# Sample pooling additions moved to GpSimd, sample group maps and gate rows moved to later merge groups

## The edit

The sample's doubling additions are issued by GpSimd, one plan step for each attention step from the first on; their ends stay on VectorE. All of the prompt's chain is done before the sample's attention. A map X now takes the prompt's two tiles; the sample's two tiles are a step XS of their own, before groups 3, 4, 5 and 6. The two halves of the gate row move from before groups 2 and 3 to before groups 4 and 5. The loads tied to them in the plan (the table `loads`) are unchanged. The copy `raw` of the attention's output gets another address.

```diff
-    chain = [s for k in POOLS for s in _chain_plan(*k)]
+    chain = [s for k in POOLS[0:4] for s in _chain_plan(*k)]
...
-COST = {"PB": 2, "PD": 2, "PA": 2, "PC": 2, "MB": 2, "MD": 2, "MA": 2, "MC": 2, "X": 3, "ROW": 8}
+COST = {"PB": 2, "PD": 2, "PA": 2, "PC": 2, "MB": 2, "MD": 2, "MA": 2, "MC": 2, "X": 2, "XS": 1, "ROW": 8}
...
     for oc in range(1, 8):
-        if oc in (2, 3):
-            dense.append(("ROW", oc - 2))
+        if oc in (4, 5):
+            dense.append(("ROW", oc - 4))
+        if oc in (3, 4, 5, 6):
+            dense.append(("XS", oc - 3))
         for t in range(2):
             dense += [s for m in "BDAC" for s in pieces(m, oc, t)]
...
+    schain = [s for k in POOLS[4:8] for s in _chain_plan(*k)]
     for i, s in enumerate(steps):
         out.append(("AS", s))
         out += chain[:2]
         chain = chain[2:]
+        if not chain:
+            out += schain[:1]
+            schain = schain[1:]
         while dense and spent < total * (i + 1) / len(steps):
             spent += COST[dense[0][0]]
             out.append(dense.pop(0))
...
-    raw = sb("raw", [128, 2, 257], F32, W + 57472)
+    raw = sb("raw", [128, 2, 576], F32, H0 + 16384 + 4 * 2304 + 1824)
...
+            elif step == "C" and k[0] == "s":
+                kind, g, n = k
+                a, b = (T1, T2) if n % 2 else (T2, T1)
+                if n == 0:
+                    e.wait_ge(*at("pool.out", ("s", g - 1) if g else ("p", 3)))
+                    e.wait_ge(*at("PS.ev", g))
+                    e.tensor_tensor(out=b[:, 1:530], in0=pT_s[:, g, 0:529], in1=pT_s[:, g, 1:530], op=ALU.add).then_inc(*inc("pool.a", k))
+                else:
+                    d = 1 << n
+                    e.wait_ge(*at("pool.a", (kind, g, n - 1)))
+                    e.tensor_tensor(out=b[:, d:531 - d], in0=a[:, d // 2:531 - d - d // 2], in1=a[:, d + d // 2:531 - d // 2], op=ALU.add).then_inc(*inc("pool.a", k))
...
-            elif step == "X":
-                e.wait_ge(*at("pool.out", ("p", k)))
-                e.wait_ge(*at("pool.out", ("s", k)))
+            elif step in ("X", "XS"):
+                e.wait_ge(*at("pool.out", ("p" if step == "X" else "s", k)))
                 e.wait_ge(*at("tables2"))
-                for t in range(4):
+                for t in ((0, 1) if step == "X" else (2, 3)):
                     b = take("main", ("X", k, t), ("X.ev", (k, t)))
                     src = pooled_p[:, k, t * 512:(t + 1) * 512] if t < 2 else pooled_s[:, k, (t - 2) * 257:(t - 1) * 257]
                     e.matmul(ps[:, b, 0:512 if t < 2 else 257], lhsT=poolw[:, k, :], rhs=src, start=True, stop=True).then_inc(*inc("X.mm", (k, t)))
...
-            elif step == "X":
-                for t in range(4):
+            elif step in ("X", "XS"):
+                for t in ((0, 1) if step == "X" else (2, 3)):
                     dst = pooled_p[:, k, t * 512:(t + 1) * 512] if t < 2 else pooled_s[:, k, (t - 2) * 257:(t - 1) * 257]
                     e.wait_ge(*at("X.mm", (k, t)))
                     e.activation(out=dst, in_=ps[:, bank[("X", k, t)], 0:512 if t < 2 else 257], func=AF.Identity, scale=psc[:, k:k + 1]).then_inc(*inc("X.ev", (k, t)))
...
-                if (kind, g) != POOLS[0]:
-                    e.wait_ge(*at("pool.out", POOLS[POOLS.index((kind, g)) - 1]))
+                if g:
+                    e.wait_ge(*at("pool.out", (kind, g - 1)))
...
-            e.wait_ge(*at("pool.s", (kind, g, g)))
+            e.wait_ge(*at("pool.s" if kind == "p" else "pool.a", (kind, g, g)))
...
-            if step == "C":
+            if step == "C" and k[0] == "p":
```

More of the change, by code:

```diff
@@ L1227, in dve_engine @@
                     e.wait_ge(*at("O.na", ("s", (n - 1) // 2, (n - 1) % 2)))
-                e.tensor_copy(out=raw[:, :, :], in_=ps[:, b:b + 2, 0:257]).then_inc(*inc("AO.cp", (j, t)))
+                e.tensor_copy(out=raw[:, :, 0:257], in_=ps[:, b:b + 2, 0:257]).then_inc(*inc("AO.cp", (j, t)))
             elif step == "DV":
@@ L1235, in dve_engine @@
                     e.wait_ge(*at("AO.cp", (j, t)))
-                    e.reciprocal(out=r[h, :], in_=raw[64 - 64 * o:128 - 64 * o, o, :]).then_inc(*inc("AO.rec", (j, t, o)))
+                    e.reciprocal(out=r[h, :], in_=raw[64 - 64 * o:128 - 64 * o, o, 0:257]).then_inc(*inc("AO.rec", (j, t, o)))
                 else:
                     e.wait_ge(*at("AO.rec", (j, t, o)))
-                    i = tt(naT_s[h, j, t * 257:(t + 1) * 257], raw[h, o, :], r[h, :], ALU.mult)
+                    i = tt(naT_s[h, j, t * 257:(t + 1) * 257], raw[h, o, 0:257], r[h, :], ALU.mult)
                     i.then_inc(*inc("O.na", ("s", j, t) if o else ("s", j, t, "left")))
```

## What the kernel has to compute

```python
def _pool_mixer(p, w_pool, s_pool):          # windows 2, 4, 8, 16: one for each of 4 channel groups
    ...                                      # groups: (sum over a centred window) / count - p
    mixed = jnp.einsum("blgc,gcd->blgd", pooled, w_pool).reshape(B, L, D_POOL)   # the group maps
    return mixed * s_pool

def _merge(pool_out, na_out, gp, gn, w_pool_proj, w_na_proj, w_o):
    a = pool_out @ w_pool_proj
    b = na_out @ w_na_proj
    return (jax.nn.sigmoid(gp) * a + jax.nn.sigmoid(gn) * b) @ w_o

x = x + ga * _merge(pool, na, gp, gn, w_pool_proj, w_na_proj, w_o)   # ga: a gate row, silu(c) @ w_mod
```

## Baseline

| | |
|---|---|
| median of 3 runs | 816.05 us (815.96 to 816.84) |
| profiled execution, its own time | 816.81 us |
| its span, slowest core | 815.3 us (cores: 809.7 to 815.3) |
| TensorE busy | 729.2 us (89% of the span) |
| VectorE busy | 471.2 us (58%) |
| ScalarE busy | 362.4 us (44%) |
| GpSimd busy | 225.7 us (28%) |
| chain that ended last, TensorE's share | 78% |

### One profiled run, no edit

One profiled execution on the slowest core, in us unless ns is written; L12 is line 12 of the kernel. 1 busy time (PEld: TensorE's weight loads), 2 busy tenths in 40 slices (PEclk: granted clock), 3 DMA queues, 4 the chain that ended last, 5 costly groups with the idle time before them and its releaser, 6 DMA issues.

```text
span 815.3 us, 14253 instructions; the slowest of 8 cores (809.7 to 815.3 us)
## 1 busy us (share of the span) xinstructions
PE 729.2 (89%) x4670; PEld 419.2 (51%) x4740; DVE 471.2 (58%) x712; ACT 362.4 (44%) x620; POOL 225.7 (28%) x248
## 2 busy tenths in 40 slices
PE   0356999997789999999898989999999999999997
PEld 0223455554445555565676456655555555544443
DVE  3045573468736755653535689888888888311112
ACT  3065355784464445422443664565565556100000
POOL 4124502420100010015252533443334444233320
PEclk9998899998899999999999999999999999999999
DMA  8998552397495775239629634722222222213111
GB/s 188 167 268 230 170 104 47 53 124 124 80 159 108 149 118 107 53 49 219 168 38 219 121 69 72 136 53 53 52 53 53 53 41 53 51 52 104 65 65 65
DMA packets 31146, 84.65 MB, mean 104 GB/s; under 512 B 7010, under 2 KB 16610, under 8 KB 25444
## 3 DMA queue, kind: packets, MB, share of 16 engines
q0 software_dynamic: 18432, 70.85, 46.3%
q1 hardware_dynamic: 12644, 12.89, 5.0%
HBM read 128.89 MB, written 10.49 MB: 171 GB/s over the span
## 4 chain that ended last, share of the span: by engine, by line
PE 78%; DMA 5%; issue 5%; DVE 5%; ACT 5%; POOL 2%; DVEq 0%; ACTq 0%; POOLq 0%
PE ps L841 17%; PE ps L860 14%; PE ps L845 9%; PE ps L752 6%; DMA sb_xin_b<-xp 5%; PE ps L778 4%; PE ps L765 3%; PE ps L804 3%; PE ps L641 2%; PE ps L716 2%; PE ps L619 2%; PE ps L630 2%; PE ps L731 2%; PE ps L605 2%; PE ps L695 1%
## 5 line engine op out<-in xcount | busy, mean ns | idle before, releaser
L1054 DVE SCALAR_TENSOR_TENSOR sb_tab<-ps,sb_cvec,sb_tab 128x510 f32<-128x510 f32 (+1 forms) x264 | 196.5, 749 | 30.6 <-ACT sb_tab L1038 12.2
L841 PE MATMUL ps<-sb_hT_p,sb_ring 128*128 128x512 bf16 x682 | 151.3, 379 | 1.8 <-DVE sb_tab L1054 0.6
L1038 ACT ACTIVATE sb_tab<-ps,sb_cvec 128x512 f32<-128x512 f32 x132 | 102.4, 777 | 94.5 <-PE ps L841 61.4
L506 POOL TENSOR_TENSOR sb_actT<-sb_tab 128x512 bf16<-128x512 f32 x66 | 84.0, 1272 | 147.7 <-ACT sb_tab L1019 147.7
L860 PE MATMUL ps<-sb_ring,sb_actT 128*128 128x512 bf16 x517 | 113.4, 379 | 0.6
L841 PEld LDWEIGHTS ps<-sb_hT_p,sb_ring 128*128 128x128 bf16 x704 | 68.6, 98 | 78.9 <-issue 0.8
L860 PEld LDWEIGHTS ps<-sb_ring,sb_actT 128*128 128x128 bf16 x528 | 51.7, 98 | 62.1
L845 PE MATMUL ps<-sb_hT_s,sb_ring 128*128 128x258 bf16 x704 | 81.0, 273 | 1.0 <-DVE sb_tab L1054 1.0
L845 PEld LDWEIGHTS ps<-sb_hT_s,sb_ring 128*128 128x128 bf16 x704 | 68.3, 97 | 14.7 <-issue 1.3
L1046 DVE TENSOR_TENSOR sb_ybuf<-ps,sb_GF 128x512 f32<-128x512 f32 x24 | 16.6, 692 | 93.3 <-PE ps L860 93.3
L962 ACT ACTIVATE sb_PT<-ps 128x514 bf16<-128x514 f32 (+1 forms) x72 | 44.3, 615 | 56.4 <-PE ps L716 55.8
(11 more groups left out here) (190 smaller groups left out, 1026.5 us busy)
## 6 DMA issues: line engine op xcount, KB each, us to landing
sb_ring<-w_mod POOLq DMA_DIRECT2D x12, 1024.0 KB, 12.3
sb_ring<-w_in POOLq DMA_DIRECT2D x11, 1024.0 KB, 16.3
sb_ring<-w_up POOLq DMA_DIRECT2D x11, 1024.0 KB, 9.9
sb_ring<-w_pn POOLq DMA_DIRECT2D x4, 1024.0 KB, 11.5
sb_xres_p<-xp POOLq DMA_DIRECT2D x8, 512.0 KB, 11.2
sb_ring<-w_down POOLq DMA_DIRECT2D x4, 1024.0 KB, 8.0
yp<-sb_ybuf SPq DMA_DIRECT2D x16, 256.0 KB, 2.0
sb_EB<-eb POOLq DMA_DIRECT2D x4, 708.0 KB, 12.2
```

The lines of the kernel that those rows point to most:

```text
L506: e.tensor_tensor(out=dst, in0=tab[:, s, 0, :], in1=tab[:, s, 1, :], op=ALU.mult).then_inc(*inc("act.T", k))
L841: i = e.matmul(ps[:, b, :], lhsT=r[:, kc, o0:o0 + 128], rhs=hT_p[:, kc, t * 512:(t + 1) * 512], start=kc == 0, stop=kc == 7)
L1038: e.activation(out=dst, in_=src, func=AF.Identity, scale=cvc[:, ch, 1:2], bias=cvc[:, ch, 3:4]).then_inc(*inc("cv.%s0" % nm, k))
L1054: return e.scalar_tensor_tensor(out=out, in0=a, scalar=s, in1=b, op0=op0, op1=op1)
```

## Expected

TensorE was taken to set the pace once the attention is under way, so its waits go straight into the end. Sum: 816 - 2.5 (gain at the start) + 13 (wait) + 1 (clock) = 827.5 us, range 819 to 832.

## Measured

Change in run time: +2.6%.

The changed kernel takes 837.01 us (median of 4 runs, 836.04 to 838.14) against 816.13 us, a ratio of 1.0255 with a 95% interval of 1.0237 to 1.0272: slower by about 21 us. All eight cores are longer (spans of 828.7 to 836.6 us against 809.7 to 815.3).

A forecast was written before the change was run, and what follows sets the result against it.

The forecast's parts named there:

- the wait on the load: At group 4's first gate matmuls: TensorE stops for the refill of ring 4, about 13 us from 302.
- the refill's time in the queue: Ring 4's load queues behind two issued at 295.12 and 297.73; three 1 MB loads at 158 GB/s take about 20 us, landing near 315.
- The lead between the row and group 4: Before group 4: new weights needed after two attention steps and one map, an estimated 2.5 us.
- The clock after the wait: Once TensorE resumes in group 4: a lower granted clock may cost 1 us more.
- The gain at the start of the stage: In 216 to 245 us: of TensorE's 4.6 us idle, 2 to 3 us are won; 2.5 in the sum.
- The second gate row: It keeps a whole group, 18 us, before its refill is used, and should cost nothing.
- The way to the other side: At group 4: queue serves the refill beside other loads, gate matmuls wait little; about 814 us; chance of faster 0.07.

## Review

### Why the prediction had the cause right and the size wrong

The forecast was 827.5 us with 819 to 832 as its range; 837.0 us was measured, 5 us above the range. The direction and the mechanism held; the wait on the load, the term that carried the sum, was sized at 13 us and was 21.1.

**The main cause: a slot is refilled right before its weights are needed.** The gate weights of merge groups 4 and 5 go into the ring slot that holds the first gate row's weights, so their load is issued only after the row's matmuls. With the row moved to just before group 4, TensorE ran into a single wait of 21.1 us, and the stage grew from 143.4 to 165.0 us. Moving only the gate row, with everything else left as it was, gave 838.3 us and a wait of 20.4 us. Moving the row one group earlier in the changed kernel gave 817.6 us and no wait on that load. So the row's place is the cause, and the loss doesn't need the other two parts of the change.

**The step that failed: the refill's time in the queue.** The prediction let the refill leave at about 300 us behind two loads of 1 MB that left at 295 and 297.7, and land near 315, some 15 us after its issue. It took 22.2 us, from 288.45 to 310.6. From the issue of the first of the three 1 MB loads to the refill's landing 26.6 us passed and not 20, and the wait began 5.7 us after that issue and not 7. Two things were missed. The positions were taken from the trace before, without moving them with the plan. Without the row and the sample's maps in front of it, group 3 ended earlier relative to the attention steps: the three 1 MB loads all left 11 to 12 us earlier than assumed, but the load of the attention's bias table (643 KB) only 5.5 us earlier than in the kernel before, where it was

```profile
288.63 0.53 POOL L439 DMA_DIRECT2D sb_EB<-eb  x1 [7.69 <-PE ps L716]
```

So this load, which had left 6.5 us ahead of the first of the others, now left 0.9 us ahead of it (1.7 us with the row moved alone). Four loads stood in one queue within 5.3 us and not three. And from the first issue to the last landing they moved 3.8 MB at a mean of 138 GB/s, where 158 had been assumed; during the wait itself it was 151 GB/s. The share of the bias table's load is read from the trace and wasn't tried apart. When the two loads that nobody needs in this stage were issued behind the refill, it landed after 9.9 us, the wait fell from 21.1 to 8.9 us and the time from 837.0 to 827.5 us. So 12 of the 21 us of wait are the order in the queue, and the rest is a load that starts with hardly any lead.

The Trainium skill, in "DMA: Bandwidth & Descriptors", section "SWDGE vs HWDGE vs iDMA", says that only one queue is allocated for the loads that GpSimd issues, and in section "Two DMAs through the same engine are not ordered", that within one queue of one DMA engine descriptors start in order. The trace fits with both: the four loads also landed in the order of their issue, at 291.5, 298.3, 305.8 and 310.6 us.

**The lead between the row and group 4** was put at 2.5 us from the row's end to the first use of the new weights. It was 1.8 (from 287.9 to 289.7), of which 1.3 were left after the load's issue: a miss of under a microsecond.

**The clock after the wait** was put at 1 us. Behind the wait, from 310.9 to 315.0 us, 4.1 us of matmuls ran at a granted clock of 0.51, that is mostly at 1.2 GHz, and so lost about 2 us. TensorE had been idle for 21 us before. The Trainium skill, in "TensorE: Matmul & The Clock Gate", section "What's actually happening", says that the array is throttled by default and that activity releases it; the trace agrees, with 0.50 right after the wait and 1.00 in the stretch before it.

**The gain at the start of the stage** was put at 2.5 us. It was there: TensorE's idle time from 216 to 245 us fell from 4.6 to 2.6 us, and with the row moved alone it stayed at 4.5. But it wasn't kept. From 330 to 368 us TensorE idled 1.5 us where the same work before idled 0.2, and the longest piece, 1.0 us, is a wait for VectorE, which had two reciprocals of 1.8 us in front of the merge's product. With the row one group earlier, where no wait on the load hides it, the changed kernel took 143.8 us for the stage against 143.4, and 1.0017 of the time before (1.0001 to 1.0034). In this arrangement the additions on GpSimd and the later maps bring no gain that can be measured: beside its smaller idle time at the start, TensorE waits 2.3 us for VectorE's product of the merge and 1.1 us for VectorE's copy of the attention's output, neither of which it does in the kernel before.

**The second gate row** was said to keep a whole group before its refill is used and so to cost nothing, and no wait on that refill shows.

The parts in one line, for the stage: 21.1 for the wait, 2.0 for the clock and 1.3 given back later, less 2.0 at the start, make 22.4; measured were 21.6, and the 0.8 between them isn't accounted for.

**The way to the other side**, a faster kernel, was that the queue serves the refill beside the others so that it lands almost in time. The loads landed one after the other, and even at the front of the queue the refill took 9.9 us with a lead of about 1 us.

One thing was not foreseen at all. With the row back in its old place and the rest of the change kept, the kernel took 820.0 us, 0.5% above the time before. The sample's pooling ended at 247 and not at 230 us, so the gate table's bias, which takes over the memory of the pooling sums, was loaded that much later. VectorE stood 2.4 us for it at the row, and TensorE 2.3 us for VectorE behind it. TensorE also waited 3.5 us, in three places, for VectorE's product of the merge. How the 4 us divide between these waits wasn't tested, nor which of the two parts brings them.

### What to carry to other kernels

When a step moves, look for what its end releases: here the matmuls of a gate row free a weight slot, and the slot's next load has to keep a lead longer than its own time and the time of all that stands in front of it in the queue. Take the positions of those other loads from the new plan and not from the old trace, since the same move shifts them too. Where a late load can't be avoided, issue it before the loads that nobody needs yet: that alone was worth 12 us of wait and 9.5 us of time here.

### What the runs showed of the hardware

A load of 1 MB took 7.8 to 10.1 us from issue to landing at or near the front of the queue and 21 to 22 us behind three others issued within 6 us, so the time of a line in the view of transfers is as much a matter of its neighbours as of its size. The addition of 128 x 529 in float32 took about 1.07 us on GpSimd and 0.71 us on VectorE.
